# Layer 0's attention scores from stacked high and low parts over 128 rows, and values of both heads as weights

### Which function is being tuned?

```python
q = apply_rope(rms_norm_2(heads(aq, N_Q_HEADS), q_norm), cos, sin)
k = apply_rope(rms_norm_2(heads(ak, N_KV_HEADS), k_norm), cos, sin)
...
y_a = global_gqa(q, k, v, k_c, v_c)          # softmax(q k^T / 8) v
y_b = hyena_branch(hu, conv_w, conv_b, w1, b1, w2, b2, freq, w3, d_skip)
y = jnp.concatenate([y_a * jax.nn.silu(ag), y_b * jax.nn.silu(hg)], axis=-1)
```

### What was edited?

For each key head the keys are copied, rounded to float32r, onto both halves of the partitions (K_STACK), and what the rounding left is put on both halves too (K_LOWS). For each query head the high part lies on the first 64 rows and the low part on the other 64 (Q_STACK). One product of the stacked queries with K_STACK and one with K_LOWS, both float32r over 128 rows with the same weights, then give the scores of layer 0. ScalarE makes the high parts after the Hyena branch's copies; VectorE makes the keys' low parts and those of four query tiles between two steps of the Hyena branch, and of the last four in attention. The gate product of 2048 columns is cut in two halves, one of them in attention. In both layers the product with the values takes the 128 columns of two heads as weights and writes 128 rows, of which the gate reads 64 as before. In layer 0 the probabilities lie elsewhere in the arena.

```diff
--- before.py
+++ after.py
@@ -209,6 +209,13 @@
                   over("B_high_2", at_yT, 2048, PW))
         N_high = (over("N_high_even", at_arena, 6144, PW), over("N_high_odd", at_proj, 22 * 512, PW))
 
+
+
+        Q_STACK = tuple(over(f"Q_stack_{i}", *((at_arena, 8704 + 512 * i) if i < 2 else (at_proj, 6 * 512 + 512 * (i - 2))),
+                             512) for i in range(8))
+        K_STACK = tuple(over(f"K_stack_{i}", at_arena, 6656 + 512 * i, 512) for i in range(2))
+        K_LOWS = tuple(over(f"K_low_{i}", at_arena, 7680 + 512 * i, 512) for i in range(2))
+
         def wide_high(p, a, b):
             at = (1, 3, 0)[p % 3] * PW
             return P_high[:, at + a:at + b]
@@ -306,10 +313,10 @@
                 r = slice(half * 64, half * 64 + 64)
                 first = 0 if stream == 0 else 2
                 us.append(dict(
-                    half=half, keys=512 if stream == 0 else 256, kind=kind,
+                    half=half, keys=512 if stream == 0 else 256, kind=kind, c=c, at=stream * S + qt * P, first=stream * S,
                     q=proj[r, (C_Q + c) * 512 + stream * S + qt * P:][:, 0:P],
                     k=proj[r, C_K * 512 + stream * S:(C_K + 1) * 512],
-                    v=lambda n: proj[:, C_V * 512 + (first + n) * P + half * 64:][:, 0:64],
+                    v=lambda n: proj[:, C_V * 512 + (first + n) * P:][:, 0:P],
                     mask=K(K_WIN + qt * S, S).rearrange("p (r c) -> p r c", r=4),
                     sink=sml[:, S_SINK + c + 4 * half:S_SINK + c + 4 * half + 1],
                     gate=proj[r, (C_G + c) * 512 + stream * S + qt * P:][:, 0:P],
@@ -321,7 +328,7 @@
                 us.append(dict(
                     half=half, keys=512, kind="neighbour",
                     q=proj[r, (C_NQ + c) * 512 + qt * P:][:, 0:P], k=proj[r, (C_NK + c) * 512:(C_NK + c + 1) * 512],
-                    v=lambda n: proj[:, (C_NV + 2 * (h // 4)) * 512 + n * S + (h % 4) * 64:][:, 0:64],
+                    v=lambda n: proj[:, (C_NV + 2 * (h // 4)) * 512 + n * S + (h % 4 // 2) * P:][:, 0:P],
                     mask=arena[:, (h * 2 + qt) * S:(h * 2 + qt + 1) * S].rearrange("p (r c) -> p r c", r=4)[:, :, ::-1],
                     gate=proj[r, (C_HG + c) * 512 + qt * P:][:, 0:P],
                     y=yT[r, (4 + c) * 512 + qt * P:][:, 0:P]))
@@ -357,11 +364,11 @@
         def qk_root(i):
             return arena[:, 9216:9728] if i % 2 else rstd[:, :]
 
-        def probs(i):
-            return arena[:, 6144 + (i % 3) * 520:][:, 0:520]
-
-        def probsT(i):
-            return arena[:, 7704 + (i % 2) * 512:][:, 0:512]
+        def probs(layer, i):
+            return arena[:, (6144 if layer else 0) + (i % 3) * 520:][:, 0:520]
+
+        def probsT(layer, i):
+            return arena[:, (7704 if layer else 4096) + (i % 2) * 512:][:, 0:512]
 
         def scores_sb(i):
             return arena[:, 4096 + (i % 2) * 520:4096 + (i % 2) * 520 + 520]
@@ -1147,7 +1154,11 @@
                 if i >= 2:
                     pe.wait_ge(sem("probs_scaled_exp"), nth(pe, "probs_scaled_exp"))
                 if u["kind"] == "plain":
-                    last = mm(bank(b)[:, 0:u["keys"]], u["q"], u["k"], True, True)
+                    pe.wait_ge(sem("qk_parts_low"), 4 + 2 * u["c"])
+                    keys = slice(u["first"], 512)
+                    q = Q_STACK[2 * u["c"] + u["half"]][:, u["at"]:u["at"] + P]
+                    mm(bank(b)[:, 0:u["keys"]], q, K_STACK[u["half"]][:, keys], True, False)
+                    last = mm(bank(b)[:, 0:u["keys"]], q, K_LOWS[u["half"]][:, keys], False, True)
                 else:
                     mm(bank(b)[:, 0:S], u["q"], u["k"][:, 0:S], True, True)
                     last = mm(bank(6 + i % 2)[:, 0:S], u["q"], u["k"][:, S:512], True, True)
@@ -1166,7 +1177,7 @@
                         pe.wait_ge(sem("probs_ready"), nth(pe, "probs_ready"))
                         for c in range(u["keys"] // P):
                             last = nc.tensor.transpose(bank(turned + i % 2)[:, c * P:(c + 1) * P],
-                                                       probs(i - 2)[:, c * P:(c + 1) * P], K(K_ID))
+                                                       probs(layer, i - 2)[:, c * P:(c + 1) * P], K(K_ID))
                         last.then_inc(sem("probs_turned"), 1)
                     if i >= 3:
                         j = i - 3
@@ -1176,10 +1187,10 @@
                             pe.wait_ge(sem("o_gated"), nth(pe, "o_gated"))
                         elif j == 0 and layer == 0:
                             pe.wait_ge(sem("hyena_y_done"), 1)
-                        o = bank(outputs + j % 2)[u["half"] * 64:u["half"] * 64 + 64, 0:P]
+                        o = bank(outputs + j % 2)[:, 0:P]
                         nch = u["keys"] // P
                         for c in range(nch):
-                            last = mm(o, u["v"](c), probsT(j)[:, c * P:(c + 1) * P], c == 0, c == nch - 1)
+                            last = mm(o, u["v"](c), probsT(layer, j)[:, c * P:(c + 1) * P], c == 0, c == nch - 1)
                         last.then_inc(sem("o_ready"), 1)
                 pe.wait_ge(sem("o_gated"), nth(pe, "o_gated", 2))
                 nth(pe, "probs_scaled_exp", 2)
@@ -1686,6 +1697,15 @@
                 for j in range(8):
                     act.wait_ge(sem("natural_ready"), nth(act, "natural_ready"))
                     f(nat[:, j * 512:(j + 1) * 512], bank(j % 2), ACT.Copy).then_inc(sem("natural_copied"), 1)
+                act.wait_ge(sem("qk_done"), 1)
+                for half in range(2):
+                    k = proj[half * 64:half * 64 + 64, C_K * 512:(C_K + 1) * 512]
+                    f(K_STACK[half][0:64], k, ACT.Copy)
+                    f(K_STACK[half][64:128], k, ACT.Copy).then_inc(sem("qk_parts_high"), 1)
+                for c in range(4):
+                    for half in range(2):
+                        f(Q_STACK[2 * c + half][0:64], proj[half * 64:half * 64 + 64, (C_Q + c) * 512:(C_Q + c + 1) * 512],
+                          ACT.Copy).then_inc(sem("qk_parts_high"), 1)
 
             def out_split_high():
                 def panel_high(j):
@@ -1723,12 +1743,12 @@
                     if j >= 2:
                         act.wait_ge(sem("o_ready"), nth(act, "o_ready"))
                     kk = us[j]["keys"]
-                    f(probsT(j)[:, 0:kk], bank(turned + j % 2)[:, 0:kk], ACT.Copy).then_inc(sem("probsT_ready"), 1)
+                    f(probsT(layer, j)[:, 0:kk], bank(turned + j % 2)[:, 0:kk], ACT.Copy).then_inc(sem("probsT_ready"), 1)
 
                 for i in range(n + 2):
                     if i < n:
                         u = us[i]
-                        pr = probs(i)
+                        pr = probs(layer, i)
                         acc = stat[:, 8 + i % 4:9 + i % 4]
                         nm = stat[:, 4 + i % 4:5 + i % 4]
                         if u["kind"] != "plain":
@@ -2505,9 +2525,31 @@
                             signal(V.tensor_tensor(nat[:, s * 1024:(s + 1) * 1024], bank(4 * s, 2), part1, ALU.mult),
                                    "hyena_z_ready")
                             if s == 0:
-                                p2 = proj[:, (C_HU + 8) * 512:(C_HU + 12) * 512]
-                                step(V.tensor_tensor(p2, p2, proj[:, C_HG * 512:(C_HG + 4) * 512], ALU.mult))
+                                for n in range(6):
+                                    qk_part_low(n)
+                            else:
+                                hyena_gate(0)
                 hyena_y(0)
+
+            def qk_part_low(n):
+
+                dve.wait_ge(sem("qk_parts_high"), n + 1)
+                r = slice(n % 2 * 64, n % 2 * 64 + 64)
+                if n < 2:
+                    k = proj[r, C_K * 512:(C_K + 1) * 512]
+                    V.tensor_tensor(K_LOWS[n][0:64], k, K_STACK[n][0:64].bitcast(F32), ALU.subtract)
+                    V.tensor_tensor(K_LOWS[n][64:128], k, K_STACK[n][0:64].bitcast(F32), ALU.subtract) \
+                        .then_inc(sem("qk_parts_low"), 1)
+                else:
+                    at = (C_Q + n // 2 - 1) * 512
+                    V.tensor_tensor(Q_STACK[n - 2][64:128], proj[r, at:at + 512], Q_STACK[n - 2][0:64].bitcast(F32),
+                                    ALU.subtract).then_inc(sem("qk_parts_low"), 1)
+
+            def hyena_gate(s):
+                p2 = proj[:, (C_HU + 8) * 512:(C_HU + 12) * 512].rearrange("p (c n) -> p c n", c=4)
+                g = proj[:, C_HG * 512:(C_HG + 4) * 512].rearrange("p (c n) -> p c n", c=4)
+                a = slice(s * S, (s + 1) * S)
+                step(V.tensor_tensor(p2[:, :, a], p2[:, :, a], g[:, :, a], ALU.mult))
 
             def hyena_y(s):
                 dve.wait_ge(sem("hyena_inverse_ready"), nth(dve, "hyena_inverse_ready"))
@@ -2549,12 +2591,15 @@
                     if 1 <= i <= n:
                         j = i - 1
```

(5 more changed lines are left out.)

### Where does the old version spend its time?

The page is one execution under the profiler, slowest core; times in us unless marked ns, Lnnn a source line. Parts: engine busy times, 40 slices in busy tenths (PEclk is TensorE's granted clock), DMA queues, the critical chain, the costliest instruction groups (busy, mean ns, idle before and its releaser), DMA issues. The chain is left out here.

```text
span 2512.8 us, 34841 instructions
## 1 busy us (share of the span) xinstructions
PE 2385.7 (95%) x13720; PEld 2028.2 (81%) x13733; DVE 1792.0 (71%) x1698; ACT 1373.1 (55%) x1357; POOL 37.3 (1%) x27
## 2 busy tenths in 40 slices
PE   7898999998898899999999999999998999999998
PEld 6898899998898788888888888888866875578867
DVE  5764655557764788888888888888876647756674
ACT  5463554446363576767676767676752320534362
POOL 0100000000100000000000000000010000000000
PEclk9999999999999899999999999999999999999989
DMA  6234466663234498989898989898951220025300
GB/s 234 99 136 150 177 244 241 244 230 138 85 137 150 170 376 328 375 329 374 328 376 329 375 329 374 330 374 330 374 203 34 91 94 0 1 72 123 92 1 18
DMA packets 81647, 531.72 MB, mean 212 GB/s; under 512 B 16919, under 2 KB 17080, under 8 KB 17336
## 3 DMA queue, kind: packets, MB, share of 16 engines
q1 hardware_dynamic: 80560, 525.21, 56.2%
q10 hardware_dynamic: 968, 4.78, 0.5%
HBM read 528.90 MB, written 1.05 MB: 211 GB/s over the span
## 5 line engine op out<-in xcount | busy, mean ns | idle before, releaser
L2218 DVE TENSOR_TENSOR ring_low<-ring,M_high 128x2048 fp32r<-128x2048 f32 x336 | 761.6, 2291 | 119.2 <-ACT M_high L1239 105.4
L1239 ACT ACTIVATE M_high<-ring 128x2048 fp32r<-128x2048 f32 x336 | 631.6, 1909 | 2.7 <-DMA ring<-panels 2.3
L423 PE MATMUL ps<-M_high,xe_parts 128*128 128x512 f32 x1792 | 600.3, 397 | 2.8 <-DVE ring_low L2218 2.8
L423 PEld LDWEIGHTS ps<-M_high,xe_parts 128*128 128x128 f32 x1792 | 337.4, 188 | 70.7 <-issue 3.0
L423 PE MATMUL ps<-ring_low,xe_parts 128*128 128x512 f32 x896 | 350.5, 391 | 0.0
L2097 DVE TENSOR_TENSOR W_low<-ring,W_high 128x2048 fp32r<-128x2048 f32 x66 | 150.0, 2291 | 101.7 <-ACT W_high L1239 101.7
L1239 ACT ACTIVATE arena<-ps 128x256 f32<-128x256 f32 (+3 forms) x243 | 115.9, 477 | 164.6 <-PE ps L423 153.2
L423 PE MATMUL ps<-h_parts,ring_low 128*128 128x256 f32 x704 | 204.0, 290 | 0.0
L423 PE MATMUL ps<-h_parts,B_high 128*128 128x256 f32 x1024 | 192.8, 290 | 10.9 <-DVE h_parts L1859 8.0
L423 PEld LDWEIGHTS ps<-ring_low,xe_parts 128*128 128x128 f32 x896 | 168.9, 189 | 32.4
L423 PE MATMUL ps<-M_high,hid_high 128*128 128x512 f32 x448 | 175.9, 393 | 2.1 <-DVE hid_low L2224 2.1
(11 more groups left out here) (266 smaller groups left out, 4438.4 us busy)
## 6 DMA issues: line engine op xcount, KB each, us to landing
ring<-panels SPq DMA_DIRECT2D x496, 1024.0 KB, 4.8
arena<-rpb SPq DMA_DIRECT2D x32, 64.0 KB, 8.0
cst<-consts SPq DMA_DIRECT2D x1, 1760.5 KB, 8.8
xT<-x SPq DMA_DIRECT2D x1, 1024.0 KB, 4.8
cT<-ctx ACTq DMA_DIRECT2D x1, 1024.0 KB, 7.9
arena<-dft ACTq DMA_DIRECT2D x1, 1024.0 KB, 10.9
y<-xT ACTq DMA_DIRECT2D x1, 1024.0 KB, 3.9
proj<-w ACTq DMA_DIRECT2D x1, 512.0 KB, 7.3
```

The source lines that it names most:

```text
L423: return nc.tensor.matmul(o, w, m, start=start, stop=stop, skip_group_check=skip)
L1239: return nc.scalar.activation(o, i, fn, **kw)
L2218: V.tensor_tensor(wide_low(q, 0, PW), ring[:, (q % RING) * PW:(q % RING + 1) * PW], moe_high(q, 0, PW).bitcast(F32), ALU.subtract).then_in ...
```

### How long did it take before?

| what | value |
|---|---|
| median of 3 runs | 2514.53 us |
| the profiled execution, its span | 2514.63 us, 2512.8 us |
| TensorE busy / VectorE / ScalarE | 95% / 71% / 55% |
| granted TensorE clock over the span | 0.978 |
| products with the values, 128*64 weights, 128 columns moved | 480 passes, 67.4 us busy |
| float32 products arena,yT, 128*128 weights, 128 columns moved | 256 passes, 31.8 us busy |
| VectorE in attention: maximum of 512 / 256 keys | 0.69 / 0.42 us |
| VectorE: scale of 512 / 256 keys | 0.49 / 0.35 us |
| VectorE: negation, reciprocal, gate of the output | 0.15, 0.17, 0.28 us |
| first and last transposes of layer 0's attention start at | 2127.9 and 2193.47 us |

### What happened to the run time?

The kernel needs nearly the same time, 0.45% less.

The changed kernel takes 2497.45 us, the median of 6 runs (2495.16 to 2503.38), beside 2510.97 us for six runs of the kernel before (2505.64 to 2515.4). The ratio is 0.9955 with a 95% interval of 0.9939 to 0.997, so 7.5 to 15.3 us less. The profiled execution took 2497.33 us, its span 2495.5 us.

A forecast was written before the change was run, and what follows sets the result against it. TensorE was taken to pace layer 0's attention, with VectorE becoming a second pacer. Gains of 6.5 us in later units and 0.9 before attention, less 2.4 in first units, net about 5 us: 2509.5 us, range 2501 to 2516.

The forecast's parts named there:

- 5 us for the scores: Whole kernel: net gain of about 5 us, all from the stacked scores in layer 0.
- the stretch ahead of attention: Before layer 0's attention: the first two scores, made there, give 0.9 us.
- the first units: Layer 0's attention: half the gate product and four query low parts, about 4.1 us on VectorE, slow them by about 2.4 us.
- the rest of the attention: Layer 0's attention: the 26 units left go from 2.12 to about 1.87 us and give 6.5 us.
- The values as 128 columns of weights should cost nothing: Product with the values: no cost, from a table with 0.14 us a pass at 64 columns and 0.12 at 128.
- that a change of group seems to cost: TensorE, layer 0's scores: 0.15 to 0.2 us added to two products' 0.46 us, about 0.62 in all.
- 10.7 had been forecast for all scores: TensorE, layer 0's attention: sixteen units each of 512 and 256 keys save 7.0 + 3.7 = 10.7 us.
- Stacked scores of 512 keys: TensorE, layer 0: from scores to next transposes 1.06 us becomes about 0.62, saving 0.44 us a unit.
- the second pacer: Layer 0's attention: VectorE's operations take about 7.0 us for four units, beside TensorE's 7.1, so it paces too.
- The low parts ahead of attention: Hyena part: eight operations (5.8 us) replace a 2.29 us product, 3.5 us more, just inside VectorE's 3.64 us wait.
- The other side: Layer 0's attention: VectorE paces all of it and gaps lower TensorE's clock, about 2522 us; slower by over 0.5% 0.04.

### Why was the prediction wrong?

The forecast was 2509.5 us, 5 us less than the median then known, in a range of 2501 to 2516. It came to 2497.45 beside 2510.97 us, below that range. The direction was right and the size was not: the likely gain is 11.3 us (2510.97 x 0.0045), with an interval of 7.5 to 15.3 us.

**The main cause.** Two gains of like size add up, and only that of the stacked scores was forecast; the other comes from the values as 128 columns of weights, which spare TensorE a change of the array's shape in every unit of both layers. With the 128-column values put alone into the kernel before, the kernel took 2502.12 us beside 2509.73 (ratio 0.9969); with the stacked scores alone it took 2502.69 beside 2509.73 (ratio 0.9973); the product of the two ratios is 0.9942, where 0.9955 (0.9939 to 0.997) was measured for both together. By the traces the scores give 1.7 us ahead of attention and 3.4 us in layer 0's attention. The values give 2.3 to 2.4 us in layer 0 and 2.8 us in layer 1 at the same granted clock. Together that is about 10.2 us. The ratios make it 6.8 us for the scores and 7.8 for the values, with intervals that hold the 5.1 and 5.2 us of the traces. The forecast had 5 us for the scores, so what it lacked is the values. That the sum for the scores came out so close is partly luck: with the scores alone the stretch ahead of attention gave 1.7 us (0.9 forecast), the first units lost 2.2 (2.4 forecast) and the rest of the attention gave 5.6 (6.5 forecast).

**The step that failed: "The values as 128 columns of weights should cost nothing".** It was priced at zero, from the busy time of a pass (0.14 us with 64 columns, 0.12 with 128). Even these two differ by an estimated 7.8 us over the 480 passes, in favour of the change, and the forecast left that out. As means over passes they also do not see the borders. Between transposes (128*128) and values (128*64) the shape changed, and between values and scores again. With 128 columns for the values a unit of layer 1 went from 2.66 to 2.53 us, 0.10 of it between transposes and values. TensorE paced that layer before (busy 86.66 of 87.27 us), so the gain counted in full in most units; in ten of them VectorE's row of operations, 2.60 us long, let only about half of it through, which is why layer 1 gained 2.8 us and not 4. When the shape was changed three extra times inside each product, a unit took 3.02 us, or 0.16 us a change. The Trainium skill, "TensorEngine Tiling (Array Packing)", section "Tiling Modes", says "Changing tiling mode (not just tile) drains the TensorE". The trace agrees that such a change costs time, 0.16 us each; what TensorE does in that time no run here shows.

**A mis-sized term: the 0.15 to 0.2 us "that a change of group seems to cost".** The forecast charged it to every change of group and left it in place. It belongs mostly to changes of shape. Where scores, transposes and values all use 128*128, two transposes take 0.22 us up to the values, 0.11 us each, where they took 0.36 before; the values over four chunks take 0.81 us where they took 1.01. With stacked scores but 64 columns of values the two take 0.31 and 1.01 us, so 0.29 us more for two changes of shape. That last comparison changes nothing but the columns of the values, and so does the run with three more changes. The borders around the scores were not taken apart in this way: there the change made 128 rows of 64 and float32r of float32 at once. TensorE's busy time in layer 0's attention fell by 15.25 us (65.58 to 50.33), where 10.7 had been forecast for all scores.

**What held.** Stacked scores of 512 keys went from 1.06 to 0.55 us (0.62 forecast). VectorE did become the second pacer. From the transposes of unit 10 to those of unit 14 the changed kernel takes 7.27 us, close to the 7.0 us that the forecast gave VectorE's own operations in four units; the kernel before takes 8.72 us. VectorE's waits ahead of the maxima fell from 17.0 to 5.3 us. That is why 15.25 us off TensorE gave only 5.69 us there. With VectorE's scaling cut short by 5.5 us in all, that attention got another 3.19 us shorter in the changed kernel (in spite of a granted clock of 0.97 in place of 1.00), but also 1.79 us shorter in the kernel before, so neither engine paces it alone.

The first units were held up by the added low parts and the half gate, as forecast, though less: the seventh transposes start 14.54 us after the first, before 12.94, so 1.6 us more where 2.4 were forecast (with the stacked scores alone it was 15.17 us, 2.2 more). The low parts ahead of attention cost nothing: VectorE's wait shrank from 3.64 to 0.21 us. The stretch ahead of attention gave 1.7 us instead of 0.9: the two scores there 0.8 and the third 0.2, and the rest, 0.7 us, at the borders between them and the last inverse transform, where the shape no longer changes, nor the type of the product (each half of the transform takes 6.72 us up to the next scores, before 7.00 and 7.11).

**The other side came only in part, and not in this kernel.** The forecast gave a small chance to a slower kernel, if VectorE paced all of layer 0's attention and the gaps lowered the granted clock there. In the profiled execution of the changed kernel the clock stayed at 1.00, although TensorE was busy for only 50.33 of 63.65 us. In both other kernels with stacked scores it fell: with the values at 64 columns TensorE was busy for 2.83 of 5.50 us, and then ran for 3.5 us at a granted clock of 0.54; with the shorter scaling it was busy for 2.31 of 5.00 us, and then ran for 3.5 us at 0.51. One execution of each was profiled, so it is luck, as far as is known, that the changed kernel kept its clock there. Such a spell is short, and both kernels were still faster than before.

**What was not the change.** The base moved as well: six runs of the kernel before have a median of 2510.97 us where the first three had 2514.53. In the compared traces 3.49 us lie ahead of the Hyena branch's last forward transforms, a point that kernels with the same program up to there reached up to 3.0 us apart, and 1.24 us between the two attentions, where no instruction changed. Of the 5.11 us that layer 1's attention lost, 2.3 are the granted clock (0.92 against 0.95): a kernel with layer 1 as before took 84.95 us there, against 87.27.

### What carries over to other kernels?

Read TensorE's time from start to start of groups and note the shape in each row: a border where the columns of the array in use change costs about 0.15 us at full clock here (0.13 us a unit in layer 1 with one change fewer, 0.16 a change with three more). For the rows this was not measured apart. Where a loop alternates short products of 64 columns with full ones, using the full shape and ignoring half of the output can be faster than the narrow one, as the values alone showed (ratio 0.9969). Before pricing a change as neutral by its mean pass, look at the group ahead of it and the one behind it, and in every layer that shares the code.

### What did the runs show that was not expected?

- A change of shape costs 0.16 us even within one accumulation of eight passes (1.46 against 0.99 us for three changes of the number of columns).
- The time until the lower clock level ends differs from run to run, and it moved layer 1's attention by 2.3 us between kernels in which that layer is the same (87.27 and 84.95 us, granted clock 0.92 and 0.95). A comparison of two traces has to be made on units at the same level: 2.66 and 2.53 us here.
- With the shapes alternating, that level lasted until 2425 us, 36 us into layer 1's attention, although TensorE was busy without a break from 2390 us on, right behind 6 us of which it had worked only 1.13. What made it last was not tried; in the kernel before it lasted until about 2403 us, 14 us into that attention. The two stretches, with the granted clock third from the end:

```profile
2384.00:2390.00 6.00, 1.13 (x5) 0.63 (x4) 5.22 (x8) 2.38 (x5) 0.00 (x0) 0.79 0.01 1
2390.00:2423.00 33.00, 33.00 (x98) 21.21 (x96) 15.89 (x47) 12.15 (x28) 0.00 (x0) 0.50 0.00 1
```
